# Two transformer blocks with product-key experts on one core: every second expert panel from 32 in split two-run form, and a ring of four panels for the expert values

## What was changed

- Of the first stage's panels 32 to 127 every second one (48) takes the split form: ScalarE makes `whi`, VectorE `wlo`, TensorE multiplies `whi` by the pair (rounded x, rest of x) in 384 columns and `wlo` by the rounded x in 192. VectorE adds the two halves of the sums, and ScalarE takes the GELU from A.
- The own x (`xtm`) stays in PSUM, banks 4 to 7, instead of being copied to SBUF. Rows of `expert_u` are gathered into three buffers instead of four. VectorE's order is now: rests of a split panel, sum of the split panel before it, one or two dot products.
- In the second stage the panels go through four slots (the ring and two in `parked`), in two transfers of 512 KB for each panel. The load of the residual (2 MB) moves from the start of that stage to its eighth panel from the end.

```diff
+PLAIN = 32
-                  ("eu", NK), ("ev", NK), ("pp", 2), ("pg", 16)):
+                  ("eu", PLAIN), ("mixed", NK - PLAIN), ("ev", NK), ("pp", 2), ("pg", 16)):
...
-            u_high = [parked[:, 4096 + D * k:4096 + D * (k + 1)] for k in range(2)]
+            spare_slots = [parked[:, 4096 + D * k:4096 + D * (k + 1)] for k in range(2)]
+            sums = [parked[:, 1024 * (h + 1):1024 * (h + 2)] for h in range(2)]
+            u_high = parked[:, 6144:6144 + D]
+        with nc.sbuf_tensor("split_x", [P, 2, KD * TD], F32R) as split_x:
+            pass
...
-        u_rows = [*spare, *u_high]
+        u_rows = [*spare, u_high]
...
+        def panel(n):
+            o = (n - PANELS["ev"]) % 4
+            return spare_slots[o - 2] if value(n) and o > 1 else ring[:, n % SLOTS, :]
...
+            def refill_value(n, i=None):
+                for h in range(2):
+                    for done in (w_lo_pool, w_lo_dve):
+                        sp.wait_ge(done, turn(i, 8, 2 * split_index(n - 4) + h + 1))
+                    fill(n, 2 * h, i)
...
+                if first == PANELS["ev"]:
+                    sp.wait_ge(panel_done, first)
+                    sp.wait_ge(S["own_step"], STEPS)
+                    for n in (first + 2, first + 3):
+                        fill(n)
+                    with sp.Fori(0, NK // 4 - 1) as i:
+                        for n in range(first + 4, first + 8):
+                            refill_value(n, i)
...
+            def project_halved(j, i=None):
+                n, p = PANELS["eu"] + j, OUT["eu"] + j
+                pe.wait_ge(evac_done, turn(i, 4, p - 3))
+                for g in range(4):
+                    upper_ready(n, g, i, 2)
+                    for k in range(4 * g, 4 * g + 4):
+                        pe.matmul(ps[:, p % 4, 0:2 * TD], block(whi, k), split_x[:, :, k * TD:(k + 1) * TD], start=(k == 0), stop=False,
+                                  skip_group_check=True)
+                    quarter_ready(n, g, i, 2)
+                    for k in range(4 * g, 4 * g + 4):
+                        mm = pe.matmul(ps[:, p % 4, 0:TD], block(wlo, k), split_x[:, 0, k * TD:(k + 1) * TD], start=False, stop=(k == KD - 1),
+                                       skip_group_check=True)
+                    mm.then_inc(quarter_used if g < 3 else panel_done, 1)
...
-            with pe.Fori(0, NK // 4 - 1) as i:
+            with pe.Fori(0, PLAIN // 4 - 1) as i:
                 for j in range(4, 8):
                     project_plain(j, i)
+            with pe.Fori(0, (NK - PLAIN) // 4) as i:
+                for j in range(PLAIN, PLAIN + 4, 2):
+                    project_halved(j, i)
+                    project_plain(j + 1, i)
...
-            for k in range(STEPS):
-                rows = u_rows[k % 4]
-                dve.wait_ge(row_in[k % 4], row_before[k % 4] + 16 * (k // 4 + 1))
-                tell("own_step", dve.tensor_tensor_reduce(rows, rows, xtm, 1.0, 0.0, ALU.mult, ALU.add, own_act[:, k:k + 1]))
+            xtm = ps[:, 4:8, :].rearrange("p b n -> p (b n)")
+            def own_dot(k):
+                b = k % len(u_rows)
+                dve.wait_ge(row_in[b], row_before[b] + 16 * (k // len(u_rows) + 1))
+                tell("own_step", dve.tensor_tensor_reduce(u_rows[b], u_rows[b], xtm, 1.0, 0.0, ALU.mult, ALU.add, own_act[:, k:k + 1]))
...
+            def add_parts(j):
+                dve.wait_ge(panel_done, PANELS["eu"] + j + 1)
+                dve.wait_ge(evac_done, OUT["eu"] + j)
+                out = ps[:, (OUT["eu"] + j) % 4, :]
+                dve.tensor_reduce(A[:, j * TD:(j + 1) * TD], out[:, 0:2 * TD].rearrange("p (a t) -> p t a", t=TD), AX.X, ALU.add) \
+                    .then_inc(evac_done, 1)
+            for m in range(turns):
+                rests_all(dve, PANELS["mixed"] + 2 * m)
+                if m:
+                    add_parts(PLAIN + 2 * m - 2)
+                for k in range(min(STEPS, m * 3 // 2), min(STEPS, (m + 1) * 3 // 2)):
+                    own_dot(k)
...
+            def panel_ahead(j, i=None):
+                for g in range(4):
+                    high_quarter(act, PANELS["eu"] + j, g, i, 4, PANELS["eu"] + j - 2)
+                (expert_added if j > PLAIN or i is not None else expert)(j - 2, i)
+                expert(j - 1, i)
...
-                if k >= 4:
-                    pool.wait_ge(S["own_step"], k - 3)
+                if k >= len(u_rows):
+                    pool.wait_ge(S["own_step"], k - len(u_rows) + 1)
```

More of the change, by code:

```diff
@@ L86, in _runs @@
     for a, b in zip(names, names[1:]):
-        first, end, split = PANELS[a], NPANELS if b is None else PANELS[b], 1 if a in SPLIT else 2 if a == "eu" else 0
+        first, end, split = PANELS[a], NPANELS if b is None else PANELS[b], 1 if a in SPLIT else {"eu": 2, "mixed": 3}.get(a, 0)
         if runs and runs[-1][2] == split:
@@ L109, in split_index @@
 def split_index(n):
-    return sum(min(n, end) - first for first, end, split in RUNS if split == 1 and first < n)
+    return sum(min(n, end) - first if split == 1 else (min(n, end) - first + 1) // 2
+               for first, end, split in RUNS if split in (1, 3) and first < n)
 def quarter_index(n):
-    return split_index(n) + min(max(n - PANELS["eu"], 0), NK)
+    return sum(min(n, end) - first for first, end, split in RUNS if split and first < n)
 def is_split(n):
-    return any(split == 1 and first <= n < end for first, end, split in RUNS)
+    return any(first <= n < end and (split == 1 or split == 3 and (n - first) % 2 == 0) for first, end, split in RUNS)
 def split_before(n):
@@ L130, in split_after @@
     return min(m for m in range(n + 1, NPANELS) if is_split(m))
-XQ = {name: 4 * k for k, name in enumerate(("hn", "merged", "y"))}
+XQ = {name: 4 * k for k, name in enumerate(("hn", "merged", "y", "eu"))}
 TILES = {name: KD * k for k, name in enumerate(("ffn", "mix2", "ffn2", "ple"))}
@@ L264, in two_blocks_kernel @@
         with nc.sbuf_tensor("parked", [P, 8192], F32) as parked:
-            res2 = parked[:, KD * T:2 * KD * T]
-            xtm = parked[:, 1024:1024 + D]
-            u_high = [parked[:, 4096 + D * k:4096 + D * (k + 1)] for k in range(2)]
+            spare_slots = [parked[:, 4096 + D * k:4096 + D * (k + 1)] for k in range(2)]
[3 more added lines that the diff above has]
+            pass
         with nc.sbuf_tensor("pair_tiles", [P, 2, 2 * TD], F32R) as pair_tiles:
@@ L438, in two_blocks_kernel @@
         spare = [area3(NK * TD + 4096 + D * k, D) for k in range(2)]
-        u_rows = [*spare, *u_high]
+        nxd = nxe.rearrange("p (k t) -> p k t", t=T)[:, :, 0:TD]
+        u_rows = [*spare, u_high]
         v_rows = [*spare, *(area3(NK * TD + D * k, D) for k in range(2))]
+        res2 = area3(12288, KD * T)
         zeros = area2(29312, NK * TD // 16)
@@ L462, in two_blocks_kernel @@
         row_in, row_before = (zeroed_row0, x_back_row1, pos_row2, parked_row3), (256, 16, 16, 16)
+        u_before_v = [16 * len(range(k, STEPS, len(u_rows))) if k < len(u_rows) else 0 for k in range(4)]
         scattered = [sem(f"scattered{b}") for b in range(2)]
@@ L486, in quarters, with value, parts_of_panel, landing @@
             return a[:, g * QUARTER:(g + 1) * QUARTER]
+        def value(n):
+            return PANELS["ev"] <= n < PANELS["ev"] + NK
+        def panel(n):
+            o = (n - PANELS["ev"]) % 4
+            return spare_slots[o - 2] if value(n) and o > 1 else ring[:, n % SLOTS, :]
+        def parts_of_panel(n):
+            return (0, 2) if value(n) else range(4)
+        def landing(n, q):
+            if value(n):
+                return 4 * (n % SLOTS) + q // 2 * 2 + (n - PANELS["ev"]) % 4 // 2
+            return 4 * (n % SLOTS) + q
+        landings, fills = {}, {}
+        for n in range(NPANELS):
+            for q in parts_of_panel(n):
+                k = landing(n, q)
+                fills[k] = fills.get(k, 0) + 16
+                landings[n, q] = fills[k]
         def turn(i, per, v):
@@ L492, in wait_landed, with high_quarter @@
         def wait_landed(eng, n, q, i=None, per=0):
-            eng.wait_ge(landed[4 * (n % SLOTS) + q], turn(i, 16 * per // SLOTS, 16 * (n // SLOTS + 1)))
-        def high_quarter(act, n, g, i=None, per=0):
-            before = split_before(n)
+            q = q // 2 * 2 if value(n) else q
+            eng.wait_ge(landed[landing(n, q)], turn(i, 4 * per if value(n) else 8 * per, landings[n, q]))
+        def high_quarter(act, n, g, i=None, per=0, before=None):
+            before = split_before(n) if before is None else before
             wait_landed(act, n, g, i, per)
@@ L503, in high_quarter @@
                 act.wait_ge(panel_done, turn(i, per, before + 1))
-            act.activation(quarters(whi, g), quarters(ring[:, n % SLOTS, :], g), ACT.Copy).then_inc(w_hi, 1)
+            act.activation(quarters(whi, g), quarters(panel(n), g), ACT.Copy).then_inc(w_hi, 1)
         def high_parts(act, n, i=None, per=0):
@@ L516, in rests @@
```

(146 more changed lines are left out.)

## The computation

```python
def peer(xn, w_pq, sub_k1, sub_k2, expert_u, expert_v):
    ...
    eidx = e1 * PEER_NKEYS + e2                       # 8 x 16 experts for each token
    gates = jax.nn.softmax(vs, axis=-1).astype(xn.dtype)
    ...
    def block(args):
        xb, ib, gb = args
        act = jax.nn.gelu(jnp.einsum('tkd,td->tk', expert_u[ib], xb))
        return jnp.einsum('tk,tkd->td', act * gb, expert_v[ib])
```

## Where the time went without the edit

| what | value |
|---|---|
| time, median of 3 runs | 3485.96 us (3478.89 to 3488.01) |
| profiled execution: own time / span | 3480.06 us / 3478.4 us |
| granted TensorE clock, mean | 0.995 |
| PE busy | 3398.6 us (98%) |
| VectorE busy | 2266.4 us (65%) |
| ScalarE busy | 1425.6 us (41%) |
| GpSimd busy | 1528.0 us (44%) |
| DMA over the span | 798.22 MB, mean 229 GB/s |

### One profiled run, no edit

The page is one execution under the profiler, slowest core; times in us unless marked ns, Lnnn a source line. Parts: engine busy times, 40 slices in busy tenths (PEclk is TensorE's granted clock), DMA queues, the critical chain, the costliest instruction groups (busy, mean ns, idle before and its releaser), DMA issues.

```text
span 3478.4 us, 67437 instructions
## 1 busy us (share of the span) xinstructions
PE 3398.6 (98%) x20692; PEld 3071.4 (88%) x20692; DVE 2266.4 (65%) x3642; ACT 1425.6 (41%) x2544; POOL 1528.0 (44%) x1085
## 2 busy tenths in 40 slices
PE   8999999999999999999999999999999899999999
PEld 6889998999888888888979999999999777777789
DVE  6779864755788888334745669322222688889885
ACT  1245455645544444556534420110000355555554
POOL 0027674555544444444515410688888211111114
PEclk9999999999999999999999999999999999999999
DMA  5444444565566665565433656999999999999965
GB/s 177 140 161 154 154 160 137 180 204 182 194 222 224 220 208 185 189 192 167 159 120 134 197 167 202 289 335 337 328 332 328 356 346 340 332 343 338 353 223 170
DMA packets 395926, 798.22 MB, mean 229 GB/s; under 512 B 68800, under 2 KB 68928, under 8 KB 378912
## 3 DMA queue, kind: packets, MB, share of 16 engines
q1 hardware_dynamic: 344304, 630.46, 54.6%
q0 software_dynamic: 51504, 166.19, 14.0%
HBM read 779.60 MB, written 16.88 MB: 229 GB/s over the span
## 4 chain that ended last, share of the span: by engine, by line
PE 44%; DVE 19%; POOL 13%; issue 10%; DMA 9%; ACT 2%; DVEq 2%; SPq 0%; ACTq 0%; POOLq 0%
POOL gates L3107 10%; DMA ring<-stream 8%; PE ps L728 7%; PE ps L721 7%; PE ps L725 7%; PE ps L688 5%; DVE arena L1464 3%; PE ps L838 2%; PE ps L842 2%; PE ps L839 2%; DVE wlo L517 2%; DVE wlo L2271 2%; DVE arena L1458 2%; DVE ps L1882 2%; DVE arena L1461 1%
## 5 line engine op out<-in xcount | busy, mean ns | idle before, releaser
L504 ACT ACTIVATE whi<-ring 128x512 fp32r<-128x512 f32 x1696 | 1037.0, 628 | 941.6 <-PE ps L728 284.1
L517 POOL TENSOR_TENSOR wlo<-ring,whi 128x512 fp32r<-128x512 f32 x458 | 611.9, 1338 | 731.4 <-ACT whi L504 730.6
L517 DVE TENSOR_TENSOR wlo<-ring,whi 128x512 fp32r<-128x512 f32 x448 | 425.0, 967 | 379.7 <-ACT whi L504 355.2
L761 PE MATMUL ps<-arena,ring 128*128 128x192 f32 x4096 | 666.0, 326 | 0.0
L761 PEld LDWEIGHTS ps<-arena,ring 128*128 128x128 f32 x4096 | 665.5, 190 | 0.2 <-issue 0.2
L3107 POOL DMA_INDIRECT gates<-arena x192 | 351.9, 1833 | 213.4 <-DVE arena L2230 155.2
L2378 ACT ACTIVATE arena<-ps 128x256 f32<-128x256 f32 (+5 forms) x307 | 116.6, 380 | 749.6 <-PE ps L761 564.1
L2271 DVE TENSOR_TENSOR wlo<-ring,whi 128x512 fp32r<-128x512 f32 x508 | 339.7, 688 | 72.9 <-ACT whi L504 57.6
L742 PE MATMUL ps<-xhl,whi 128*128 128x512 f32 x1408 | 384.5, 394 | 0.0
L721 PE MATMUL ps<-xhl,whi 128*128 128x256 f32 x1856 | 305.5, 287 | 2.3 <-ACT xhl L578 1.4
L728 PE MATMUL ps<-xhl,wlo 128*128 128x256 f32 x1856 | 299.9, 284 | 4.6 <-POOL wlo L525 2.1
(11 more groups left out here) (297 smaller groups left out, 5516.8 us busy)
## 6 DMA issues: line engine op xcount, KB each, us to landing
ring<-stream SPq DMA_DIRECT2D x2380, 256.0 KB, 4.0
gates<-arena POOLq DMA_DIRECT2D x16, 768.0 KB, 4.6
arena<-gates POOLq DMA_DIRECT2D x32, 384.0 KB, 9.1
gates<-arena POOLq DMA_INDIRECT x192, 6.2
res<-xT SPq DMA_DIRECT2D x4, 512.0 KB, 7.6
res<-xT POOLq DMA_DIRECT2D x1, 2048.0 KB, 11.0
outT<-res POOLq DMA_DIRECT2D x1, 2048.0 KB, 9.6
parked<-outT POOLq DMA_DIRECT2D x1, 2048.0 KB, 13.5
```

Source lines behind the costliest of these rows:

```text
L504: act.activation(quarters(whi, g), quarters(ring[:, n % SLOTS, :], g), ACT.Copy).then_inc(w_hi, 1)
L517: eng.tensor_tensor(quarters(wlo, g), quarters(ring[:, n % SLOTS, :], g), quarters(whi, g).bitcast(F32), ALU.subtract).then_inc(done, 1)
L761: mm = pe.matmul(ps[:, p % 4, 0:TD], slot(n, k), nxe[:, k * T:k * T + TD], start=(k == 0), stop=(k == KD - 1))
```

## Expected

GpSimd's rows were taken to bound the first stage, transfers the second. Gains of 4 to 10 us, 28 us, and a few us from the later residual load summed to about -37 us: 3449 us, range 3410 to 3495.

## On the chip

New time over old: 0.9836, so faster.

The changed kernel takes 3425.62 us (median of 4, 3424.51 to 3426.98) against 3482.43 us (median of 4) for the kernel before on the same chip: a ratio of 0.9836, 95% interval 0.9818 to 0.9855, 57 us less. Its profiled execution has a span of 3424.2 us, 54.2 us less than before.

A forecast was written before the change was run, and what follows sets the result against it.

The forecast's parts named there:

- The second stage waits for transfers, and idle DMA time is there to be used: Second stage: transfers set its 4.90 us a panel, at DMA share 0.94 and 340 GB/s; the change should use the idle share.
- 4.68 us a panel, 28 us saved: Second stage: four panels in flight and doubled transfers bring 4.90 us a panel to 4.68, saving 28 us over 128 panels.
- Transfers of twice the size help as well: Second stage: doubled transfer size, together with four panels in flight, uses idle DMA share; joint gain 28 us.
- A split panel at three quarters of the wide one, 4.23 us; 48 us to be had: First stage: a split panel costs 4.23 us against 5.64 for a wide one; 48 panels would save about 48 us.
- The rows hold the first stage, so that 4 to 10 us are left: First stage: TensorE waits for gathered rows, so the stage ends near 2714 us and only 4 to 10 us are gained.
- Rows at 7.3 us instead of 8.0, since x in PSUM frees GpSimd: First stage: dots with an operand in PSUM may stop stretching scatters; rows at 7.3 us, last dot at 2667 us.
- The transfers would not have given the whole gain there either: First stage: DMA already runs at 333 GB/s, so it could not give the whole 48 us either.
- The way to the other side, 3520 us with rows at 8.0 us and transfers at 340 GB/s: Both stages: rows stay at 8.0 us or slow, first stage ends at 2760 us, transfers stay; 3520 us; slower given 0.17.

The follow-up runs named there:

- half rows alone: Changed kernel with each gather of expert_u fetching 4 KB a row instead of 8 KB, dot product over those 1,024 elements, all scatters kept: 3422.57 us, ratio 0.982.

## Afterwards

### Why the prediction was nearly right, and which term was too small

The forecast was 3449 us, 37 us less, in a range of 3410 to 3495; measured were 3425.62 us, 57 us less. Direction and range held, and so did the mechanism of each stage; one term was mis-sized. The main cause of the measured outcome is the second stage's depth of four panels: the kernel before with the second stage's part alone took 3434.76 us (49 us less than the 3484.18 us beside it), and the changed kernel with two slots instead of four took 3491.92 us, the whole gain gone. Of the 49 us, 6 to 7 may be the late residual load (an estimate: the old stage made 29 matmuls fewer in its first 37 us than its later pace would give); no run has it alone.

- *The second stage waits for transfers, and idle DMA time is there to be used.* Right. Before, ScalarE waited 146.6 us of 530 us for landings; after, for none.
- *4.68 us a panel, 28 us saved.* This is the term that was mis-sized: 4.53 us a panel in the middle of the stage and 50.0 us for the whole. With four panels in flight TensorE never waits between 2760 and 3290 us and sets the pace itself, 240 us / 1060 matmuls = 0.226 us for each of 20. Neither share in the window before gave that bound. The DMA share of 0.94 left 6% to gain, but the rate rose by 8% at a share of 0.97. TensorE's busy time, 230.42 us / 49 = 4.70 us a panel, is too long, because matmuls around a wait count for more (0.50 us behind one in the last line below). The bound was to be read from start to start, where TensorE waits for nothing; the first two lines lie 20 matmuls apart, in the kernel before:

```profile
3000.77 0.39 PE L867 MATMUL ps<-whi,pair_tiles 128*128 128x512 f32 x1
...
3005.30 0.39 PE L867 MATMUL ps<-whi,pair_tiles 128*128 128x512 f32 x1
...
3006.97 0.50 PE L867 MATMUL ps<-whi,pair_tiles 128*128 128x512 f32 x1 [0.38 <-ACT whi L504]
```

From 3000.77 to 3005.30 us are 4.53 us, and 128 x (4.90 - 4.53) = 47 us.

- *Transfers of twice the size help as well.* Wrong. With four slots and 256 KB transfers the kernel took 3427.35 us, at 370 GB/s. The Trainium skill, in "DMA: Bandwidth & Descriptors", section "Bandwidth", advises batches of 1 MiB or more; no run here shows that need, since with four panels in flight 256 KB did as well as 512 KB.
- *A split panel at three quarters of the wide one, 4.23 us; 48 us to be had.* Too good: it takes 4.72 us, and a pair saves 10.46 - 9.81 = 0.65 us, 31 us in all.
- *The rows hold the first stage, so that 4 to 10 us are left.* Right, though they do not hold it alone (two points below): the second stage begins 6.1 us earlier. VectorE waited 91.8 us for rows between 2222 and 2710 us, and TensorE 15.9 us for the rests behind them. That the stage ended at 2714 us as forecast is in part luck: the last dot product ended at 2660 us and not at 2667, and what followed it took 54 us and not 47.
- *Rows at 7.3 us instead of 8.0, since x in PSUM frees GpSimd.* Nearly right, 7.1 us; see below.
- *The transfers would not have given the whole gain there either.* Right, and it was the subtler half. With 56 of the 192 scatters left out, VectorE never waited for a row, but the kernel took 3423.76 us in the median (one execution of four took 3405.8), with TensorE waiting for ScalarE and the ring. With half rows alone it took 3422.57 us. With both it took 3404.2 us, and panels 32 to 127 took 471.5 us instead of 493.5. Whether the second limit is the transfers' rate or a ring of only two slots beside it stays open.
- *The way to the other side, 3520 us with rows at 8.0 us and transfers at 340 GB/s.* Did not come, since rows came every 7.1 us and the transfers rose to 367 GB/s.

### What to carry to other kernels

When an engine waits for landings while the transfers have a few per cent of idle time, count the panels in flight before the bytes of a transfer: two more slots were worth most of 50 us here, and with four slots twice the size nothing. The gain ends where the next engine is full, so size it by that engine's time for a panel, read from start to start where it waits for nothing. Where a cheaper matmul brings nothing, expect two limits close together: lifting either one alone moved panels 32 to 127 by 1 to 3 us in the traces, both by 22.

### What the runs showed of the hardware

A dot product with both operands in SBUF lengthened the indirect transfer that GpSimd was issuing: 2.57 us beside it against a median of 1.55. With one operand in PSUM it does not, while the rests, with both inputs in SBUF, still do. Timeline of the changed kernel, POOL and DVE:

```profile
2401.29 1.94 POOL L3251 DMA_INDIRECT gates<-arena  x1 [0.30 <-issue]
...
2404.83 1.57 POOL L3251 DMA_INDIRECT gates<-arena  x1 [0.30 <-issue]
...
2399.91 2.50 DVE L559 TENSOR_TENSOR wlo<-ring,whi 128x512 fp32r<-128x512 f32 x4
...
2404.03 2.29 DVE L2330 CUSTOM_DVE_ANT_0 arena<-arena,ps 128x2048 f32<-128x2048 f32 x1 [1.15 <-DMA arena<-expert_rows,arena]
```

The scatter beside the dot product takes 1.57 us, the one beside the rests 1.94; the longest of the 192 fell from 3.51 to 2.03 us, and the time from the first scatter to the last from 513.5 to 456.3 us. These two are no exceptions. Counted over the two whole traces: before, the 116 scatters with no dot product beside them took 1.54 to 1.66 us, the 76 beside one 2.15 us in the median and up to 3.51; after, the 59 beside a dot product and nothing else of VectorE took at most 1.57 us. The Trainium skill says so in "SBUF — State Buffer", section "Who interferes with whom": an instruction of VectorE with at most one input in SBUF leaves GpSimd alone (its 2-port modes aside), one with two contends with a GpSimd instruction that reads SBUF. The trace agrees (1.57 and 1.94 us).

The second stage moved 367 to 370 GB/s with four slots (512 and 256 KB a transfer), 340 GB/s with two slots and 256 KB, 330 GB/s with two and 512 KB. The Trainium skill gives about 358 GB/s as the limit of memory for a core, half of what two cores share ("DMA: Bandwidth & Descriptors", section "Specifications"); the 367 to 370 GB/s measured here, where the kernel runs on one core, lie above it, and the measurement decides.
